# Squares added on GpSimd ahead of TensorE's sums, in the state-space mixer and in gated linear attention

## The chip, the cores and the metric

The kernel runs on one core of one Trainium2 chip. A core has five engines that run their own instruction streams and wait for each other on semaphores: TensorE (PE in the profile, with its weight loads as PEld), VectorE (DVE), ScalarE (ACT), GpSimd (POOL), and SyncE (SP), which issues the DMAs. The metric is the device time of one execution in microseconds, lower is better.

## The reference

Three layers on a sequence of 512 frames of 1024 channels, in float32. The first is a hybrid layer: one input projection feeds a gated delta rule (8 heads) and a state-space mixer (SSD, 16 heads in 2 groups). The outputs of both are joined and projected. The other two layers are an attention mixer and a gated linear attention mixer. Each of the three layers ends in a gated feed-forward network. What the change touches are two normalizations by the root mean square, one in each of two mixers:

```
# state-space mixer: y is gated, then normalized over the 512 channels of each of 2 groups
y = y.reshape(bsz, s, SSD_D) * jax.nn.silu(z_s.astype(f32))
y = rms_norm(y.reshape(bsz, s, SSD_GROUPS, SSD_D // SSD_GROUPS),
             ssd_norm_w.reshape(SSD_GROUPS, SSD_D // SSD_GROUPS))
...
# gated linear attention: o is normalized over the 256 channels of each of 4 heads, then gated
o = rms_norm_2(o, o_gain).reshape(b, s, GLA_VALUE_WIDTH).astype(h.dtype)
return (o * jax.nn.silu(r)) @ w_out
```

where `rms_norm` is `x * rsqrt(mean(x*x) + eps) * w`.

## The kernel before

Activations lie with channels on the 128 partitions and the 512 frames along the free dimension, so a tile is 128x512 and 1024 channels are 8 tiles. A **unit** is the product of 1024 input channels with 128 output channels: 8 steps of 3 matmuls each (24 matmuls of 128x512), as weights and activations are split into a high and a low part and the products high*high, high*low and low*high are added up in a PSUM bank (lines 256 to 258 in `multiply`; in the output projection of the first layer lines 2636 to 2638). The high part of a unit's weights is copied by ACT (`split_hi`, line 188), the low part is computed by DVE (`split_lo`, line 194), both a unit or two ahead of TensorE. SP loads raw weights as buffers come free.

The order of the work on each engine is written out by hand, function by function: `gla_act`, `gla_dve`, `gla_pool`, `gla_pe` for the attention, and `ssd_act`, `ssd_dve`, `ssd_pool`, `ssd_pe` for the state-space mixer. Each engine works through its list in order, and waits on semaphores.

A sum over channels is a sum over partitions, so TensorE makes it: a product with the 128x128 matrix of ones (`ones`), which adds up the 128 channels of a tile of squares, and puts the sum on every partition. Several tiles are added up in the same PSUM bank.

*State-space mixer.* For each of two groups, ACT squares four gated tiles (`gate_squares`, line 2328) into `sd_sq`, and `ssd_sums` (line 2502) adds them up with four products. The first group's sums stand between units 7 and 8 of the remaining projection (`rest_pe`). The second group's stand in `mix_pe`, after the second unit of the output projection (its input halves are `DH`, `DL` and `HH`, `HL`). ACT then takes the logarithm and the exponential (`gate`, lines 2332 and 2334), DVE normalizes (`normed`, line 2439), and ACT and DVE split the result into high and low (lines 2356, 2461). GpSimd prepares decay operands for the chunks (`u_of`, line 2476).

*Gated linear attention.* The attention itself interleaves with the units that compute the output gate `r` (the units `R0` to `R0 + 7`). After the last chunk ACT squares the eight tiles of the output (line 667), four behind gate unit 4 and four behind unit 5. TensorE adds them up in pairs, one pair a head (`head_sums`, line 880): heads 0 and 1 ahead of unit 6, heads 2 and 3 in its middle. ACT makes the roots (`head_rms`, lines 628 and 630), after a table load (line 162). DVE multiplies output, gain and gate (`gate`, line 762) and then by the root (`hn`, line 791). ACT copies the high part of that (`split_high`, line 694, tile `PH`), DVE subtracts it for the low part (`low`, line 767, tile `PL`). The output projection that follows (`project`) needs `PH` and `PL` tile by tile.

The adds on GpSimd that the kernel already has are `squares_pool` (line 346) and `later_pool` (line 374), each a chain of 128x512 adds into one tile. All such adds count on one semaphore, `sq_added`; the planning loop at the end of the program gives each stage its starting count as `c["add"]`.

Of the kernel before, what the change touches and what calls it, by code (L numbers as in the profile page):

```python
# [64 lines left out]
def program(nc, x_in, w8, w11, par_in, cst_in, small_in, out, plan):  # L65
    cols = columns()
    ctx = ExitStack()
    with ctx:
# [544 lines left out]
        def gla_act(act, c):  # L613
# [12 lines left out]
            def head_rms(h):  # L626
                act.wait_ge(g_sum, 2 * h + 2)
                nc.scalar.activation(gla_rs[h][:, :], bank[h][:, :], ACT.Ln, scale=1 / 256, bias=col("eps")).then_inc(g_ln, 1)
                act.wait_ge(g_ln, h + 1)
                nc.scalar.activation(gla_rs[h][:, :], gla_rs[h][:, :], ACT.Exp, scale=-0.5).then_inc(g_rs, 1)  # L630
# [28 lines left out]
            for j in range(2 * GH - 2):  # L659
                read(R0 + j, tile(gla_r, j), ACT.Silu)  # L660
                if 1 <= j <= GC // 2:
                    gla_o_act(act, 2 * j - 2)
                    gla_o_act(act, 2 * j - 1)
                if GC // 2 <= j < GC // 2 + 2:
                    act.wait_ge(g_ocopied, GC)
                    for k in range(4 * (j - GC // 2), 4 * (j - GC // 2) + 4):
                        nc.scalar.activation(gla_sq[k][:, :], tile(gla_o, k), ACT.Square).then_inc(g_sq, 1)
# [28 lines left out]
        def gla_dve(dve, c):  # L696
# [78 lines left out]
            for k in range(KD - 2):  # L775
                gate(k)
# [25 lines left out]
        def gla_pool(pool, c):  # L802
            pool.wait_ge(acc_read, c["t"] + 1)
            nc.gpsimd.memset(tile(gla_reset, 0), 1.0).then_inc(g_reset, 1)
            pool.wait_ge(g_reset, 1)
            nc.gpsimd.memset(tile(gla_reset, 0)[:, 0:S:CH], 0.0).then_inc(g_reset, 1)

# [6 lines left out]
        def gla_pe(pe, c):  # L814
# [62 lines left out]
            def head_sums(h):  # L877
                for k in range(2 * h, 2 * h + 2):
                    pe.wait_ge(g_sq, k + 1)
                    nc.tensor.matmul(bank[h][:, :], ones, gla_sq[k][:, :], start=k % 2 == 0, stop=k % 2 == 1).then_inc(g_sum, 1)  # L880
# [1420 lines left out]
        def ssd_act(act, c):  # L2301
# [21 lines left out]
            def gate_squares(g):  # L2323
                for k in range(4):
                    act.wait_ge(d_yg, 4 * g + k + 1)
                    if g:
                        act.wait_ge(d_sum, 4)
                    nc.scalar.activation(sd_sq[k][:, :], sd_x[g][k], ACT.Square).then_inc(d_sq, 1)

            def gate(g):  # L2330
                act.wait_ge(d_sum, 4 * g + 4)
                nc.scalar.activation(sd_t[:, :], bank[3][:, :], ACT.Ln, scale=1 / 512, bias=col("eps")).then_inc(d_ln, 1)
                act.wait_ge(d_ln, g + 1)
                nc.scalar.activation(sd_t[:, :], sd_t[:, :], ACT.Exp, scale=-0.5).then_inc(d_rs, 1)
# [135 lines left out]
        def ssd_pool(pool, c):  # L2470
# [7 lines left out]

            pool.wait_ge(g_o, NH)
            u_of(0, 0)  # L2480
            for g in range(2):
                for k in range(NC):
# [13 lines left out]
                    elif g == 0:  # L2496
                        u_of(1, 0)

        def ssd_sums(pe, g):
            for k in range(4):  # L2500
                pe.wait_ge(d_sq, 4 * g + k + 1)
                nc.tensor.matmul(bank[3][:, :], ones, sd_sq[k][:, :], start=k == 0, stop=k == 3).then_inc(d_sum, 1)

        def ssd_pe(pe, c):
# [76 lines left out]
            ssd_sums(pe, 0)  # L2581
# [43 lines left out]
        def mix_pe(pe, c):  # L2625
            for m, (k, h) in enumerate(MIX):
# [13 lines left out]
                if m == 1:  # L2640
                    ssd_sums(pe, 1)
# [44 lines left out]
        for at_, (kind, arg) in enumerate(plan):  # L2686
# [33 lines left out]
            elif kind == "gla":  # L2720
                stages.append((kind, arg, c, None))
                for key, more in (("u", 25), ("t", 25), ("w8", 25), ("scaled", 25), ("hn", KD), ("hh", KD), ("h", KD)):
                    n[key] += more
            elif kind == "l1":
                stages.append((kind, arg, c, None))
                for key, more in (("u", 53), ("t", 53), ("w8", 53), ("hh", 2 * KD), ("h", 2 * KD)):
                    n[key] += more
            elif kind == "project1":
                stages.append((kind, arg, c, at_ == len(plan) - 2))
# [251 lines left out]
```

## Time and profile before

| | |
|---|---|
| Median of 3 runs | 2153.03 us (2147.13 to 2154.74) |
| The profiled execution | 2149.57 us, of which its span is 2147.8 us |
| Mean granted clock of TensorE | 0.995 of full |
| TensorE busy | 2098.5 us (98%) |
| DVE, ACT, GpSimd busy | 1212.0 us (56%), 906.0 us (42%), 326.6 us (15%) |
| Chain that ended last | TensorE 92%, DVE 4%, ACT 2% |

The page shows the busy time of each engine and the chain of work that ended last: from the last instruction back, at each step, to what released it. The timeline and the waits then show single instructions, by their time from the start of the span. Records of matmuls overlap, since they are pipelined: the time that one takes from TensorE is the distance between starts, not its length. The granted clock is TensorE's, as a share of its full 2.4 GHz; half of it is 1.2 GHz.

### The profile page before, as it was taken

The page shows a single profiled execution, that of the slowest core. Times are in us where ns is not written, and L with a number is a line of the kernel's source. Part 1 is how long each engine was busy: PE and PEld are TensorE (multiplying, and loading weights), DVE is VectorE, ACT ScalarE, POOL GpSimd, SP SyncE. Part 2 cuts the span into 40 slices and gives each one's busy share as a digit, 9 for nine tenths or more (in the row PEclk, how much of TensorE's full clock was granted, in tenths as well). Part 3 has the DMA queues.
Part 4 walks back from the last instruction along what each step waited for, and adds up shares of the span by engine and source line. Part 5 has one row for each costly group of instructions (what it writes and reads, how often), then busy time and mean ns, then how long its engine had stood idle before and what let it go on. Part 6 is the DMA issues. An engine that isn't in the chain of part 4 may idle for free.

```text
span 2147.8 us, 26841 instructions
## 1 busy us (share of the span) xinstructions
PE 2098.5 (98%) x9776; PEld 1699.6 (79%) x9776; DVE 1212.0 (56%) x1663; ACT 906.0 (42%) x1282; POOL 326.6 (15%) x266
## 2 busy tenths in 40 slices
PE   6999999999999999999999999999999999999999
PEld 4778888878868888887766888888868878888887
DVE  5898755765366666225544566653354465666522
ACT  5883445434244444224564444442242354444411
POOL 0001221220112222001301122220000012222200
PEclk9999999999999999999999999999999999999999
DMA  7323222122212223222211232332222122222321
GB/s 235 94 75 96 82 77 71 49 69 73 95 67 94 93 96 120 95 82 67 69 40 49 89 98 98 98 114 94 86 69 88 60 73 94 98 98 97 115 95 66
DMA packets 81481, 188.96 MB, mean 88 GB/s; under 512 B 19824, under 2 KB 40432, under 8 KB 81392
## 3 DMA queue, kind: packets, MB, share of 16 engines
q1 hardware_dynamic: 81392, 187.75, 26.9%
q8 instruction: 59, 0.97, 0.2%
q14 instruction: 30, 0.25, 0.0%
HBM read 178.28 MB, written 9.44 MB: 87 GB/s over the span
## 4 chain that ended last, share of the span: by engine, by line
PE 92%; DVE 4%; ACT 2%; issue 1%; DMA 0%; POOL 0%; SPq 0%; DVEq 0%; ACTq 0%
PE acc L256 23%; PE acc L258 23%; PE acc L257 23%; PE bank L1248 1%; PE bank L232 1%; PE bank L1730 1%; PE bank L234 1%; PE bank L233 1%; PE acc L2636 1%; PE acc L2637 1%; PE acc L2638 1%; PE bank L2021 1%; PE bank L256 1%; PE bank L258 1%; PE bank L257 1%
## 5 line engine op out<-in xcount | busy, mean ns | idle before, releaser
L256 PE MATMUL acc<-HH,whi 128*128 128x512 f32 x1600 | 644.1, 403 | 6.8 <-DVE wlo L194 4.3
L258 PE MATMUL acc<-HH,wlo 128*128 128x512 f32 x1600 | 626.2, 391 | 0.0
L257 PE MATMUL acc<-HL,whi 128*128 128x512 f32 x1600 | 625.3, 391 | 0.0
L188 ACT ACTIVATE whi<-raw 128x1024 fp32r<-128x1024 f32 (+1 forms) x293 | 324.1, 1107 | 567.0 <-PE acc L258 537.7
L194 DVE TENSOR_TENSOR wlo<-raw,whi 128x1024 fp32r<-128x1024 f32 (+1 forms) x293 | 399.7, 1365 | 283.3 <-ACT whi L188 283.3
L256 PEld LDWEIGHTS acc<-HH,whi 128*128 128x128 f32 x1600 | 302.1, 189 | 73.8 <-DVE wlo L194 9.5
L258 PEld LDWEIGHTS acc<-HH,wlo 128*128 128x128 f32 x1600 | 301.5, 188 | 64.8
L257 PEld LDWEIGHTS acc<-HL,whi 128*128 128x128 f32 x1600 | 302.3, 189 | 62.5 <-issue 4.1
L256 PE MATMUL acc<-FH,whi 128*128 128x512 f32 x528 | 205.8, 390 | 0.0
L257 PE MATMUL acc<-FL,whi 128*128 128x512 f32 x528 | 205.4, 389 | 0.0
L258 PE MATMUL acc<-FH,wlo 128*128 128x512 f32 x528 | 205.4, 389 | 0.0
L391 DVE TENSOR_TENSOR acc<-acc,rs 128x512 f32<-128x512 f32 x150 | 104.8, 699 | 176.7 <-PE acc L258 176.7
L483 POOL TENSOR_TENSOR taps<-taps,taps 128x512 f32<-128x512 f32 x66 | 85.5, 1296 | 508.5 <-DVE taps L469 453.5
L448 ACT ACTIVATE FH<-taps 128x512 f32 (+1 forms) x66 | 41.7, 633 | 199.4 <-POOL taps L483 199.4
L256 PEld LDWEIGHTS acc<-FH,whi 128*128 128x128 f32 x528 | 99.1, 188 | 20.9 <-issue 0.2
L257 PEld LDWEIGHTS acc<-FL,whi 128*128 128x128 f32 x528 | 99.1, 188 | 20.9 <-issue 0.2
L258 PEld LDWEIGHTS acc<-FH,wlo 128*128 128x128 f32 x528 | 99.1, 188 | 20.5
L346 POOL TENSOR_TENSOR hn<-hn,sq 128x512 f32<-128x512 f32 x24 | 36.8, 1531 | 412.4 <-ACT sq L339 412.4
L469 DVE SCALAR_TENSOR_TENSOR taps<-acc,par,taps 128x510 f32<-128x510 f32 x117 | 87.6, 748 | 14.7 <-DVE taps L465 0.5
L488 POOL TENSOR_TENSOR FL<-taps,FH 128x512 f32 (+1 forms) x66 | 85.5, 1295 | 59.9 <-ACT FH L448 59.9
L439 ACT ACTIVATE taps<-acc,par 128x512 f32<-128x512 f32 x117 | 89.1, 762 | 0.6 <-DVE acc L391 0.6
L465 DVE SCALAR_TENSOR_TENSOR taps<-acc,par,taps 128x511 f32<-128x511 f32 x117 | 86.7, 741 | 0.0
(393 smaller groups left out, 2666.8 us busy)
## 6 DMA issues: line engine op xcount, KB each, us to landing
raw<-w SPq DMA_DIRECT2D x257, 512.0 KB, 3.5
raw<-w SPq DMA_DIRECT2D x48, 704.0 KB, 3.9
X<-x SPq DMA_DIRECT2D x4, 512.0 KB, 5.4
x_dram<-small SPq DMA_DIRECT2D x8, 256.0 KB, 4.3
xt_dram<-small SPq DMA_DIRECT2D x8, 256.0 KB, 3.7
a_dram<-l_am SPq DMA_DIRECT2D x8, 256.0 KB, 3.4
l_xt<-xt_dram SPq DMA_DIRECT2D x8, 256.0 KB, 3.3
l_x<-x_dram SPq DMA_DIRECT2D x8, 256.0 KB, 3.2
```

Source lines behind the costliest of these rows:

```text
L188: nc.scalar.activation(hi[:, 0:kt * P], raw[u % RAW][:, 0:kt * P], ACT.Copy).then_inc(w_hi_ready, 1)
L194: nc.vector.tensor_tensor(lo[:, 0:kt * P], raw[u % RAW][:, 0:kt * P], hi[:, 0:kt * P].bitcast(F32), ALU.subtract).then_inc(w_lo_ready, 1)
L256: nc.tensor.matmul(a[:, :], wh, tile(hi, k), start=start and k == 0, stop=False)
L257: nc.tensor.matmul(a[:, :], wh, tile(lo, k), start=False, stop=False)
L258: last = nc.tensor.matmul(a[:, :], wl, tile(hi, k), start=False, stop=stop and k == kt - 1)
L391: nc.vector.tensor_tensor(a[:, :], a[:, :], rs[:, :], ALU.mult).then_inc(scaled, 1)
L439: nc.scalar.activation(taps[j][:, :], a[:, :], ACT.Identity, scale=w(2), bias=w(3)).then_inc(tap_ready, 1)
L448: nc.scalar.activation(o, taps[j - 1][:, :], ACT.Copy).then_inc(fh_ready, 1)
L465: nc.vector.scalar_tensor_tensor(out=taps[j][:, 1:S], in0=a[:, 0:S - 1], scalar=w(1), in1=taps[j][:, 1:S], op0=ALU.mult, op1=ALU.add).then ...
L469: nc.vector.scalar_tensor_tensor(out=taps[j][:, 2:S], in0=a[:, 0:S - 2], scalar=w(0), in1=taps[j][:, 2:S], op0=ALU.mult, op1=ALU.add).then ...
L483: nc.gpsimd.tensor_tensor(taps[2 * b][:, :], taps[2 * b][:, :], taps[2 * b + 1][:, :], ALU.mult).then_inc(prod_ready, 1)
L488: nc.gpsimd.tensor_tensor(o, taps[2 * b][:, :], h.bitcast(F32), ALU.subtract).then_inc(f_ready, 1)
```

## The change

In both mixers GpSimd adds the squares ahead of TensorE's sums. In the state-space mixer three chained adds put a group's four squares into one tile, and TensorE makes one sum instead of four, for each of the two groups. In the attention one add for each head puts its two squares into one, and TensorE makes four sums instead of eight. There ACT now makes all eight squares behind gate unit 4, and DVE makes five of the products of output and gate there (`gate(0)` to `gate(4)`) and the sixth after unit 5's split, where all six stood before. In `ssd_pool` the adds of group 0 come ahead of the decay operands of the first chunk of group 1.

```diff
 # gla_act
             def head_rms(h):
-                act.wait_ge(g_sum, 2 * h + 2)
+                act.wait_ge(g_sum, h + 1)
...
-                if GC // 2 <= j < GC // 2 + 2:
+                if j == GC // 2:
                     act.wait_ge(g_ocopied, GC)
-                    for k in range(4 * (j - GC // 2), 4 * (j - GC // 2) + 4):
+                    for k in range(KD):
                         nc.scalar.activation(gla_sq[k][:, :], tile(gla_o, k), ACT.Square).then_inc(g_sq, 1)
 # gla_dve
                     state(2 * j + 1)
-            for k in range(KD - 2):
-                gate(k)
+                if j == GC // 2:
+                    for k in range(5):
+                        gate(k)
+            gate(5)
 # gla_pool
+            for h in range(GH):
+                pool.wait_ge(g_sq, 2 * h + 2)
+                nc.gpsimd.tensor_tensor(gla_sq[2 * h][:, :], gla_sq[2 * h][:, :], gla_sq[2 * h + 1][:, :],
+                                        ALU.add).then_inc(sq_added, 1)
 # gla_pe
             def head_sums(h):
-                for k in range(2 * h, 2 * h + 2):
-                    pe.wait_ge(g_sq, k + 1)
-                    nc.tensor.matmul(bank[h][:, :], ones, gla_sq[k][:, :], start=k % 2 == 0, stop=k % 2 == 1).then_inc(g_sum, 1)
+                pe.wait_ge(sq_added, c["add"] + h + 1)
+                nc.tensor.matmul(bank[h][:, :], ones, gla_sq[2 * h][:, :], start=True, stop=True).then_inc(g_sum, 1)
 # ssd_act
                     if g:
-                        act.wait_ge(d_sum, 4)
+                        act.wait_ge(d_sum, 1)
...
             def gate(g):
-                act.wait_ge(d_sum, 4 * g + 4)
+                act.wait_ge(d_sum, g + 1)
 # ssd_pool
+            def squares_of(g):
+                for k in range(1, 4):
+                    pool.wait_ge(d_sq, 4 * g + k + 1)
+                    if k > 1:
+                        pool.wait_ge(sq_added, c["add"] + 3 * g + k - 1)
+                    nc.gpsimd.tensor_tensor(sd_sq[0][:, :], sd_sq[0][:, :], sd_sq[k][:, :], ALU.add).then_inc(sq_added, 1)
...
                     elif g == 0:
+                        squares_of(0)
                         u_of(1, 0)
-
-        def ssd_sums(pe, g):
-            for k in range(4):
-                pe.wait_ge(d_sq, 4 * g + k + 1)
-                nc.tensor.matmul(bank[3][:, :], ones, sd_sq[k][:, :], start=k == 0, stop=k == 3).then_inc(d_sum, 1)
+            squares_of(1)
+
+        def ssd_sums(pe, c, g):
+            pe.wait_ge(sq_added, c["add"] + 3 * g + 3)
+            nc.tensor.matmul(bank[3][:, :], ones, sd_sq[0][:, :], start=True, stop=True).then_inc(d_sum, 1)
 # the planning loop
-                for key, more in (("u", 25), ("t", 25), ("w8", 25), ("scaled", 25), ("hn", KD), ("hh", KD), ("h", KD)):
+                for key, more in (("u", 25), ("t", 25), ("w8", 25), ("scaled", 25), ("hn", KD), ("hh", KD), ("h", KD), ("add", GH)):
...
-                for key, more in (("u", 53), ("t", 53), ("w8", 53), ("hh", 2 * KD), ("h", 2 * KD)):
+                for key, more in (("u", 53), ("t", 53), ("w8", 53), ("hh", 2 * KD), ("h", 2 * KD), ("add", 6)):
```

How the instructions then stand, at three places. On TensorE at the first group's sums of the state-space mixer (`sd_sq` are the squares, `cst` holds the ones; the units before and after are lines 256 to 258), before:

```order
L257 MATMUL acc<-HL,whi_58 128x512
L258 MATMUL acc<-HH,wlo_60 128x512
L2502 MATMUL bank<-sd_sq_202,cst 128x512 [waits ssd_sq_ready]
L2502 MATMUL bank<-sd_sq_203,cst 128x512 [waits ssd_sq_ready]
L2502 MATMUL bank<-sd_sq_204,cst 128x512 [waits ssd_sq_ready]
L2502 MATMUL bank<-sd_sq_205,cst 128x512 [waits ssd_sq_ready]
L256 MATMUL acc<-HH,whi_57 128x512 [waits acc_read,w_lo_ready]
```

and in the changed kernel:

```order
L257 MATMUL acc<-HL,whi_58 128x512
L258 MATMUL acc<-HH,wlo_60 128x512
L2515 MATMUL bank<-sd_sq_202,cst 128x512 [waits sq_added]
L256 MATMUL acc<-HH,whi_57 128x512 [waits acc_read,w_lo_ready]
L257 MATMUL acc<-HL,whi_57 128x512
```

One sum stands where four stood, and it waits for GpSimd's adds instead of ACT's squares.

On ACT in the attention, from the last copies of the output (line 687) to the first root, before:

```order
L687 ACTIVATE gla_o<-bank 128x8x64 [waits gla_o_done] x2
L667 ACTIVATE gla_sq_111<-gla_o 128x512 [waits gla_o_copied]
L667 ACTIVATE gla_sq_112<-gla_o 128x512
L667 ACTIVATE gla_sq_113<-gla_o 128x512
L667 ACTIVATE gla_sq_114<-gla_o 128x512
L188 ACTIVATE whi_57<-raw_53 128x1024 [waits unit_done,raw_in0]
L622 ACTIVATE gla_r<-acc 128x512 [waits scaled]
L667 ACTIVATE gla_sq_115<-gla_o 128x512 [waits gla_o_copied]
L667 ACTIVATE gla_sq_116<-gla_o 128x512
L667 ACTIVATE gla_sq_117<-gla_o 128x512
L667 ACTIVATE gla_sq_118<-gla_o 128x512
L162 ACT_TABLE_LOAD
```

and in the changed kernel:

```order
L667 ACTIVATE gla_sq_114<-gla_o 128x512
L667 ACTIVATE gla_sq_115<-gla_o 128x512
L667 ACTIVATE gla_sq_116<-gla_o 128x512
L667 ACTIVATE gla_sq_117<-gla_o 128x512
L667 ACTIVATE gla_sq_118<-gla_o 128x512
L188 ACTIVATE whi_57<-raw_53 128x1024 [waits unit_done,raw_in0]
L622 ACTIVATE gla_r<-acc 128x512 [waits scaled]
L162 ACT_TABLE_LOAD
L628 ACTIVATE gla_rs_119<-bank,par 128x512 [waits gla_sum_done]
```

The last four squares moved ahead of the split of weights and the read of gate unit 5, and the table load follows that read.

On DVE in the same place (line 391 scales a unit's result), before:

```order
L194 TENSOR_TENSOR wlo_60<-raw_56,whi_58 128x1024 [waits w_hi_ready]
L391 TENSOR_TENSOR acc<-acc,rs 128x512 [waits unit_done]
L194 TENSOR_TENSOR wlo_59<-raw_53,whi_57 128x1024 [waits w_hi_ready]
L762 SCALAR_TENSOR_TENSOR gla_o<-gla_o,par,gla_r 128x512 [waits acc_read,gla_sq_ready] x6
L791 TENSOR_TENSOR hn_66<-gla_o,gla_rs_119 128x512 [waits gla_o_normed,gla_rs_ready]
```

and in the changed kernel:

```order
L194 TENSOR_TENSOR wlo_60<-raw_56,whi_58 128x1024 [waits w_hi_ready]
L762 SCALAR_TENSOR_TENSOR gla_o<-gla_o,par,gla_r 128x512 [waits acc_read,gla_sq_ready] x5
L391 TENSOR_TENSOR acc<-acc,rs 128x512 [waits unit_done]
L194 TENSOR_TENSOR wlo_59<-raw_53,whi_57 128x1024 [waits w_hi_ready]
L762 SCALAR_TENSOR_TENSOR gla_o<-gla_o,par,gla_r 128x512 [waits acc_read,gla_sq_ready]
L793 TENSOR_TENSOR hn_66<-gla_o,gla_rs_119 128x512 [waits gla_o_normed,gla_rs_ready]
```

Five of the six products moved ahead of the scale of gate unit 5.

## Rows read from the trace of the kernel before

**Rows 1.** The page: busy time and share of TensorE; the chain that ended last, by engine

```profile
PE 2098.5 (98%) x9776; PEld 1699.6 (79%) x9776; DVE 1212.0 (56%) x1663; ACT 906.0 (42%) x1282; POOL 326.6 (15%) x266
...
PE 92%; DVE 4%; ACT 2%; issue 1%; DMA 0%; POOL 0%; SPq 0%; DVEq 0%; ACTq 0%
```

**Rows 2.** Line 880: count, duration in ns (min/median/max), first and last start

```profile
L880 PE MATMUL bank<-gla_sq,cst x16: 590/592/592, 1717.5 to 1726.7; 128*128 128x512 f32 x16
```

**Rows 3.** Timeline, SSD's first group: start, us, engine, line, operation [idle before <-releaser]

```profile
424.14 1.15 ACT L2328 ACTIVATE sd_sq<-conv_out 128x512 f32<-128x512 f32 x2
425.20 1.14 ACT L2328 ACTIVATE sd_sq<-sd_x_rest 128x512 f32<-128x512 f32 x2
...
426.26 3.59 PE L2502 MATMUL bank<-sd_sq,cst 128*128 128x512 f32 x8
...
429.92 0.39 PE L257 MATMUL acc<-HL,whi 128*128 128x512 f32 x1
...
427.63 1.23 DVE L194 TENSOR_TENSOR wlo<-raw,whi 128x1024 fp32r<-128x1024 f32 x1 [1.53 <-ACT whi L188]
```

**Rows 4.** Adds on GpSimd and DVE: timeline rows, and two lines' durations in ns

```profile
614.09 4.91 POOL L374 TENSOR_TENSOR squares<-squares 128x512 f32<-128x512 f32 x3 [30.85 <-ACT squares L324]
614.99 1.50 DVE L194 TENSOR_TENSOR wlo<-raw,whi 128x1024 fp32r<-128x1024 f32 x1 [0.71 <-ACT whi L188]
...
L346 POOL TENSOR_TENSOR hn<-hn,sq x24: 1294/1590/1864, 880.9 to 1781.6; 128x512 f32<-128x512 f32 x24
...
L409 DVE TENSOR_TENSOR X<-X,hn x16: 682/684/694, 597.0 to 989.9; 128x512 f32<-128x512 f32 x16
...
448.51 2.04 POOL L2476 TENSOR_TENSOR sd_u<-t_ld,cst 128x512 f32<-128x512 f32 x2 [42.21 <-PE bank L2512]
```

**Rows 5.** TensorE's waits from 420 to 560: us in total, times, longest

```profile
PE bank L2560 <- DVE sd_xdt L2377: 1.8, 1, 1.8
PE bank L2541 <- ACT sd_x_second L2295: 1.3, 1, 1.3
```

**Rows 6.** Windows: length, busy PE, PEld, DVE, ACT, POOL, then clock, DMA share, GB/s

```profile
226.10:229.60 3.50, 0.01 (x1) 0.04 (x1) 2.28 (x6) 0.18 (x1) 0.00 (x0) 1.00 0.50 145
229.60:236.00 6.40, 6.40 (x45) 5.88 (x45) 3.62 (x6) 2.70 (x4) 3.53 (x2) 1.00 0.63 142
631.80:635.00 3.20, 0.03 (x1) 0.00 (x0) 3.17 (x5) 1.94 (x3) 0.55 (x1) 0.87 0.00 0
635.00:641.00 6.00, 5.99 (x14) 4.72 (x15) 3.50 (x5) 2.41 (x4) 2.57 (x2) 0.50 0.25 87
1743.00:1747.00 4.00, 3.91 (x10) 3.09 (x11) 2.09 (x4) 2.45 (x4) 0.00 (x0) 0.57 0.39 131
```

**Rows 7.** Timeline, SSD's second group

```profile
506.02 2.44 ACT L2328 ACTIVATE sd_sq<-sd_x_second 128x512 f32<-128x512 f32 x4 [0.21 <-DVE sd_x_second L2434]
...
512.34 3.59 PE L2502 MATMUL bank<-sd_sq,cst 128*128 128x512 f32 x8
...
516.00 0.39 PE L2637 MATMUL bank<-DL,whi 128*128 128x512 f32 x1
...
512.95 2.36 DVE L194 TENSOR_TENSOR wlo<-raw,whi 128x1024 fp32r<-128x1024 f32 x2 [1.44 <-ACT whi L188]
```

**Rows 8.** Timeline of ACT and DVE, attention, around the squares

```profile
1712.79 2.19 ACT L667 ACTIVATE gla_sq<-gla_o 128x512 f32<-128x512 f32 x4
1717.79 1.06 ACT L188 ACTIVATE whi<-raw 128x1024 fp32r<-128x1024 f32 x1 [2.80 <-PE acc L258]
...
1717.71 0.70 DVE L391 TENSOR_TENSOR acc<-acc,rs 128x512 f32<-128x512 f32 x1 [6.67 <-PE acc L258]
...
1720.02 4.05 DVE L762 SCALAR_TENSOR_TENSOR gla_o<-gla_o,par,gla_r 128x512 f32<-128x512 f32 x6
```

**Rows 9.** TensorE's wait behind the attention; a piece of the chain of work

```profile
PE acc L256 <- DVE PL L767: 2.9, 1, 2.9
...
1719.33 2.08 ACT gla_sq L667 x4
```

More of the change, by code:

```diff
@@ L2580, in ssd_pe @@
             rest_pe(pe, c, 7)
-            ssd_sums(pe, 0)
+            ssd_sums(pe, c, 0)
             for k in range(8, 11):
@@ L2640, in mix_pe @@
                 if m == 1:
-                    ssd_sums(pe, 1)
+                    ssd_sums(pe, c["l1"], 1)
                 if m == len(MIX) - 2:
@@ L2725, in program @@
                 stages.append((kind, arg, c, None))
-                for key, more in (("u", 53), ("t", 53), ("w8", 53), ("hh", 2 * KD), ("h", 2 * KD)):
+                for key, more in (("u", 53), ("t", 53), ("w8", 53), ("hh", 2 * KD), ("h", 2 * KD), ("add", 6)):
                     n[key] += more
             elif kind == "project1":
+                c["l1"] = stages[-1][2]
                 stages.append((kind, arg, c, at_ == len(plan) - 2))
```

## The prediction

> **What bounds the kernel now.** I read the page first: its busy shares and the chain that ended last [rows 1]. TensorE is busy for 98% of the span and is 92% of the chain, so an edit is worth what it takes from TensorE's time where TensorE never waits, and otherwise what it takes from the wait that ends last there. Next I read the instructions that the change touches [rows 2]: one sum, a product with the 128x128 ones, stands as two matmul records, so the 8 sums of each mixer are 16 records. Then I read the timeline around the four places where they stand, because the record's length (592 ns) is not what it costs. The first block of SSD runs from 426.26 to where the next unit's first matmul truly begins; that record is drawn long, so I take the start of the second (429.92) less one step of 0.23, which is 429.69 [rows 3]. That is 3.43 us for 8 records: 0.43 us a record, 0.86 us a sum. The other three blocks are drawn just alike. Ten of sixteen sums go, 8.6 us of TensorE. What has to be read place by place is what TensorE, ACT or DVE waits for then.
>
> **SSD, first group.** Now the squares end at about 424.7, 425.3, 425.8 and 426.3, and the sums start at 426.26, just as the last arrives: no wait [rows 3]. In the changed kernel the one sum stands at the same place of TensorE's order, but waits for three chained adds on GpSimd, which can begin only at 425.38 (the second square, plus 0.08). The nearest row is three chained adds of the same shape with one weight split beside them on DVE: 4.91 us [rows 4]; here too one such split comes (427.63). So the adds end at 430.3, the sum at 431.2, and the next unit starts 1.5 us later than now (429.69): the new wait of 4.0 us eats more than the 2.57 us of three sums removed. Everything behind the sum in TensorE's order, unit 8 first, waits with it; none of it can go ahead. Bounds: adds of 1.29 us, the shortest of their kind [rows 4] (3.9 for three: 0.5 us later than now), and adds of 1.86, the longest (5.6: 2.2 later). I take 1.5, from the row with the same chain and the same neighbour. No later wait gives it back: up to 560 TensorE has two more, of 1.3 and 1.8 us [rows 5], and both are for ACT and DVE work that begins with TensorE's own units, so they move along.
>
> An add of this shape, both inputs in SBUF, takes DVE 0.68 us at the median [rows 4], and GpSimd 1.29 and more. The Trainium skill (GPSIMD Engine Reference, 4.1 Engine selection) advises against this placement: an elementwise add belongs on VectorE, and GpSimd is about twice as slow with two inputs. Taken as twice 0.68, three adds would be an estimated 4.1 us and the loss here 0.7 us, against 1.5 from the measured chain; the sum below uses the chain.
>
> **The clock behind that wait.** The granted clock tells what a long wait may cost. TensorE stood 2.9 us ahead of 1743.1 [rows 9], and then the clock was at a mean of 0.57 for 4.0 us, the lower level of 1.2 GHz for most of it: 0.43 x 4.0 = 1.7 us of work lost [rows 6]. Ahead of 635.0 it stood 3.2 us, and the clock was 0.50 for 6.0 us: 3.0 us lost. But ahead of 229.6 it stood 3.5 us and the clock stayed at 1.00 (2.4 GHz). The new wait of 4.0 us is longer than all three and comes, as the first two, behind units of 128x512 products without a gap. I take 1.7, bounds 0 and 3.0.
>
> **SSD, second group.** Now the block starts at 512.34 and the next unit at 516.00 - 0.23 = 515.77 [rows 7]. The second of the four squares ends near 507.25, so the adds may run from 507.3 and by the same 4.91 us end at 512.2, just in time; by adds of 1.86, at 512.9. Either way the sum is over by 513.2 to 513.8. But then something else is late: the low half of the weights of that next unit, the first of the two splits of DVE at 512.95 (2.36 us for two, so the first ends at 514.1) [rows 7]. TensorE starts at 514.2, and the gain is 1.55 of the 2.57 us. Bounds: 2.6 if the splits were not late, 1.2 if GpSimd slows them as in rows 4 (1.50 for 1.23). The gated halves that follow are wanted only two units later.
>
> **Gated linear attention.** Here two blocks of four sums become two of two, 3.43 us less on TensorE. The adds have room: the second square ends near 1713.9, two adds of up to 1.86 end by 1717.7, and TensorE wants the second at 1717.5 + 0.86 = 1718.4; the last two are done by 1721.5 and wanted from about 1722. What ends last is not TensorE, however. It ends this stage with a wait of 2.9 us, up to 1743.09, for the last low half of the mixer's output, PL [rows 9]. The chain behind that goes back through ACT and DVE, link by link with gaps of hundredths of a microsecond, to ACT's four squares at 1719.33, 2.08 us long [rows 9]. These are what the change takes out: they move ahead of ACT's split, into its idle 2.80 us before 1717.79 (four squares take 2.19) [rows 8], and end at 1717.2. So the table load, the roots, the normed tiles and PL all come 2.1 us sooner. The sums do not hold them: two are done by 1719.4, and the first root would start at 1720.6. TensorE itself comes 3.4 us sooner, so its wait grows from 2.9 to 4.2 us, and the stage gains 2.1 us, not 3.4. Bounds: 3.4, if DVE's part of the chain shortened too, and 1.0, if the second head's adds or the gates hold up the first root. The low clock behind the wait is there already (1.7 us); I leave it, with bounds of -1.7 and +1.3 from the same two other rows.
>
> **Edits with no cost of their own.** Five gates come ahead of DVE's scale at 1717.71. DVE idles 6.67 us before that [rows 8], and five gates at 4.05 / 6 = 0.68 us take 3.4 from about 1713.4; with 0.28 more for each of the two adds beside them, as the split of rows 4 shows (1.50 for 1.23), 4.0, up to 1717.4. They were no bound where they stood: gates and first root ended together at 1724.1, so without this move they would have become the next thing late, by the 2.1 us. GpSimd's decay operands for the second group now come behind the first group's adds, at about 430.3 to 432.8; they are wanted at 448.5, in a stretch where GpSimd idles 42 us [rows 4]. No DMA is issued or moved: the SP queue's order is unchanged, and its transfers are released by splits.
>
> **The sum.** +1.5 (first wait) + 1.7 (its clock) - 1.55 (second group) - 2.1 (attention) = -0.45 us. Against the profiled execution's own time of 2149.57 (a span of 2147.8 and 1.8 around it) that is 2149.1. That execution lies 3.46 below the median of the three runs shown, 2153.03; on the scale of the median the forecast is **2152.6 us**, no change. Below 0.5%, or 10.8 us, a measurement of this kernel cannot be told from no change.
>
> **Rivals.**
> 1. All ten sums are gained and no wait takes their place: -8.6, 2144.4 us. For it, TensorE's 98%. Against it, the start of the adds in rows 3 and the chain in rows 9. Chance 0.06.
> 2. The clock does not fall at the first group, as ahead of 229.6: -2.15, 2150.9 us. Chance 0.2. The Trainium skill (TensorE: Matmul & The Clock Gate, Why this matters for your kernels) warns that idle gaps throw TensorE back to half rate; by it this rival falls away; behind two of the three waits of rows 6 the trace agrees.
> 3. Slower: the first group's wait is followed by a low clock as long as that behind 635.0. That happens if the whole unit after the wait still runs at 1.2 GHz; it costs 3.0 instead of 1.7 there, and decides once that stretch exceeds some 4.3 us (1.7 + 0.45 = 2.15 us lost). With the adds at their slow end (2.2) it gives 2.2 + 3.0 - 1.55 - 2.1 = +1.55, 2154.6 us. For it, the wait is longer than any of rows 6. Against it, only one of three rows does this. Chance 0.22.
> 4. The gates and squares do not really come sooner, since ACT or DVE is held by something else there: the attention gains 0 and the result is +1.65, 2154.7 us. Against it, the idle 2.80 and 6.67 us of rows 8. Chance 0.05.
>
> The forecast itself has 0.45, and 0.02 is left for what I don't see. None of these reaches 10.8 us: even all bounds on the slow side give 2.2 + 3.0 - 1.2 - 1.0 + 1.3 = +4.3. The range takes in rivals 2 to 4 and the bounds, and the 7.6 us by which the three runs differ: **2147 to 2157 us**. Rival 1 lies outside. Faster by over 0.5%: 0.02; within: 0.95; slower: 0.03.
>
> **What would show it.** Right: in the timeline, one sum near 430.3 with TensorE idle some 4 us before it, three adds on GpSimd of 4 to 5 us in all, then matmuls 0.43 instead of 0.23 us apart for some 3 to 4 us; in the second group DVE's split, not GpSimd, as TensorE's releaser; in the attention TensorE's last wait at 4 us and PL 2.1 us sooner relative to the end of the sixth output-gate unit. Wrong: no idle TensorE ahead of the first group's sum; a wait for GpSimd at the attention's sums, which my times exclude by 0.5 us; or a span that differs by more than 5 us with these waits as forecast, which would put the time elsewhere.

## The result, and the profile after

| | before | after |
|---|---|---|
| Median | 2152.25 us (2145.78 to 2154.74, 19 runs) | 2156.98 us (2152.59 to 2159.85, 19 runs) |
| The profiled execution | 2149.57 us, span 2147.8 | 2154.46 us, span 2152.7 |

The ratio is 1.0025, interval [1.0016, 1.0033]: 4.7 us slower. That is less than the 0.5% that was called no change, but the interval lies wholly on the slower side. The forecast was 0.45 us faster.

The page of the changed kernel has 20 matmul records fewer than [rows 1], as ten sums went, and TensorE's share of the chain fell from 92 to 90%:

```profile
PE 2095.2 (97%) x9756; PEld 1698.3 (79%) x9756; DVE 1219.4 (57%) x1663; ACT 906.0 (42%) x1282; POOL 340.5 (16%) x276
...
PE 90%; DVE 5%; ACT 3%; issue 1%; DMA 0%; POOL 0%; SPq 0%; DVEq 0%; ACTq 0%; POOLq 0%
```

TensorE's busy time fell by 3.3 us, and its waits grew by more. From 420 to 560 they are (total, times, longest):

```profile
PE bank L2515 <- POOL sd_sq L2489: 3.9, 1, 3.9
PE bank L2573 <- DVE sd_xdt L2382: 1.8, 1, 1.8
PE bank L2554 <- ACT sd_x_second L2300: 1.3, 1, 1.3
PE bank L2649 <- DVE wlo L194: 1.2, 1, 1.2
```

**SSD, first group**, in the timeline after (compare [rows 3]):

```profile
427.05 1.16 ACT L2333 ACTIVATE sd_sq<-conv_out 128x512 f32<-128x512 f32 x2
428.10 1.14 ACT L2333 ACTIVATE sd_sq<-sd_x_rest 128x512 f32<-128x512 f32 x2
428.28 4.90 POOL L2489 TENSOR_TENSOR sd_sq<-sd_sq,sd_sq 128x512 f32<-128x512 f32 x3 [24.05 <-ACT sd_sq L2333]
...
430.53 1.52 DVE L194 TENSOR_TENSOR wlo<-raw,whi 128x1024 fp32r<-128x1024 f32 x1 [1.53 <-ACT whi L188]
...
433.23 1.65 PE L2515 MATMUL bank<-sd_sq,cst 128*128 128x512 f32 x2 [3.90 <-POOL sd_sq L2489]
...
435.10 0.63 PE L257 MATMUL acc<-HL,whi 128*128 128x512 f32 x1
435.53 0.63 PE L258 MATMUL acc<-HH,wlo 128*128 128x512 f32 x1
```

The adds begin with the second square, and TensorE stands 3.9 us for them. Behind the wait its matmuls are 0.43 us apart instead of 0.23, at a granted clock of 0.59 (windows before, behind, and further on; columns as in [rows 6]):

```profile
427.00:433.00 6.00, 2.33 (x11) 1.59 (x9) 4.36 (x6) 3.96 (x7) 4.43 (x3) 1.00 0.25 87
433.00:437.20 4.20, 3.97 (x9) 2.65 (x10) 2.15 (x4) 2.24 (x3) 2.17 (x3) 0.59 0.39 125
437.20:441.00 3.80, 3.80 (x18) 3.13 (x17) 1.84 (x3) 1.00 (x2) 0.00 (x0) 1.00 0.01 4
```

The squares start 2.91 us later than before (the clock fell at 229 in this execution, far ahead of the edit), and ACT's first operation on a unit further on (the read of the same unit's sum), at 447.29 before, lies at 453.44, 6.15 later. The difference, 3.2 us, is the price of this group: 1.5 for the wait and 1.7 for the clock, to the tenth what the prediction took.

**SSD, second group** (compare [rows 7]). The squares come at 513.86, 7.84 us later than before:

```profile
515.17 5.23 POOL L2489 TENSOR_TENSOR sd_sq<-sd_sq,sd_sq 128x512 f32<-128x512 f32 x3 [19.95 <-ACT sd_sq L2333]
...
516.85 2.40 DVE L2466 TENSOR_TENSOR HL<-conv_out,HH 128x512 fp32r<-128x512 f32 x2 [1.22 <-ACT HH L2361]
519.17 2.38 DVE L2466 TENSOR_TENSOR HL<-sd_x_rest,HH 128x512 fp32r<-128x512 f32 x2
521.47 2.35 DVE L194 TENSOR_TENSOR wlo<-raw,whi 128x1024 fp32r<-128x1024 f32 x2
...
522.74 0.50 PE L2649 MATMUL bank<-DH,whi 128*128 128x512 f32 x1 [1.16 <-DVE wlo L194]
523.08 0.40 PE L2650 MATMUL bank<-DL,whi 128*128 128x512 f32 x1
```

Before, the same two pairs of subtractions took:

```profile
509.02 1.29 DVE L2461 TENSOR_TENSOR HL<-conv_out,HH 128x512 fp32r<-128x512 f32 x2 [1.22 <-ACT HH L2356]
510.23 1.29 DVE L2461 TENSOR_TENSOR HL<-sd_x_rest,HH 128x512 fp32r<-128x512 f32 x2
```

Beside GpSimd's adds each pair takes 2.4 us instead of 1.29, and pushes the split that TensorE waits for back with it. The unit's second matmul stands at 523.08 instead of 516.00 [rows 7], 7.08 us later; the squares were 7.84 later, so the group gains 0.8 us.

**Gated linear attention** (compare [rows 8, 9]):

```profile
1717.02 4.28 ACT L667 ACTIVATE gla_sq<-gla_o 128x512 f32<-128x512 f32 x8
...
1717.68 7.54 DVE L762 SCALAR_TENSOR_TENSOR gla_o<-gla_o,par,gla_r 128x512 f32<-128x512 f32 x5 [2.42 <-ACT gla_sq L667]
...
1718.25 6.43 POOL L811 TENSOR_TENSOR gla_sq<-gla_sq,gla_sq 128x512 f32<-128x512 f32 x4 [143.38 <-ACT gla_sq L667]
...
1725.15 0.69 DVE L391 TENSOR_TENSOR acc<-acc,rs 128x512 f32<-128x512 f32 x1
...
1725.87 0.60 ACT L622 ACTIVATE gla_r<-acc 128x512 f32<-128x512 f32 x1 [2.80 <-DVE acc L391]
...
1748.14 0.80 PE L256 MATMUL acc<-PH,whi 128*128 128x512 f32 x1 [3.71 <-DVE PL L767]
```

Before, the last of these stood at:

```profile
1743.09 0.50 PE L256 MATMUL acc<-PH,whi 128*128 128x512 f32 x1 [2.86 <-DVE PL L767]
```

TensorE's waits there in the changed kernel (total, times, longest):

```profile
PE acc L256 <- DVE PL L767: 4.1, 2, 3.7
PE acc L256 <- DVE wlo L194: 2.3, 1, 2.3
```

The five gates take 7.54 us, and DVE comes to the scale of the sixth output-gate unit about 3 us late; ACT idles 2.80 us for that scale, and the roots stand behind it. The squares were 4.23 us later than before, and the unit behind the last PL starts at 1748.14 instead of 1743.09, 5.05 later. The stage loses 0.8 us where 2.1 were to be gained. The last wait of some 4 us that the prediction named as a sign of being right did come (3.7), but it says nothing of the stage: PL itself is 0.8 us later, and 2.3 us of another wait, for a split of weights, stand ahead of it.

So by the profiles the three edits give +3.2 - 0.8 + 0.8 = +3.2 us. The two executions differ by 4.9; the rest is half-clock stretches elsewhere, which come and go from run to run. For the runs I split each time into **clock work**, (1 - granted clock) x span, and the rest (the clock is given to 0.001, some 2 us a run, so only means over many runs count). "Before" here is the 35 runs made beside the first experiments.

| us, means | time | clock work | rest |
|---|---|---|---|
| before (35 runs) | 2150.7 | 12.8 | 2137.8 |
| after (19) | 2156.4 | 16.4 | 2139.9 |
| SSD part alone (12) | 2155.3 | 16.5 | 2138.8 |
| SSD part, wait filled with products (12) | 2151.0 | 11.5 | 2139.5 |
| attention part alone (12) | 2151.8 | 13.3 | 2138.5 |
| attention, squares and gates early, no adds on GpSimd (12) | 2149.0 | 11.1 | 2137.9 |
| attention part, gates late (12) | 2149.5 | 11.8 | 2137.6 |
| SSD part, adds of first group on DVE (12) | 2152.2 | 14.7 | 2137.5 |
| SSD part, first sum later (10) | 2145.0 | 9.4 | 2135.5 |
| the same, and half of the attention's adds (5) | 2142.5 | 9.4 | 2133.1 |
| the same, second group reordered (5) | 2141.8 | 8.6 | 2133.3 |

The change costs 2.1 us of the rest and 3.6 of clock work. The clock work has a standard error of 0.4 us for the 35 runs and of 0.7 to 1.0 for the rows of 12 and 19. The 19 runs before in the table of the result have a mean of 2151.4, 0.7 above these 35; their clocks are not on record, so up to 0.7 of the 5.7 us can be the batch.

### The profile page after: what moved, and what is told of

Same layout as the page of the kernel before. It is cut to its first block, busy times and chain, and to the rows that moved or that the text cites. A ratio compares the mean times of both kernels' runs of the same rounds, so it can differ in the third digit from the quotient of the medians.

```text
span 2152.7 us, 26815 instructions
## 1 busy us (share of the span) xinstructions
PE 2095.2 (97%) x9756; PEld 1698.3 (79%) x9756; DVE 1219.4 (57%) x1663; ACT 906.0 (42%) x1282; POOL 340.5 (16%) x276
## 4 chain that ended last, share of the span: by engine, by line
PE 90%; DVE 5%; ACT 3%; issue 1%; DMA 0%; POOL 0%; SPq 0%; DVEq 0%; ACTq 0%; POOLq 0%
PE acc L256 23%; PE acc L258 23%; PE acc L257 23%; PE bank L1253 1%; PE bank L232 1%; PE bank L1735 1%; PE bank L234 1%; PE bank L233 1%; PE bank L2026 1%; PE acc L2650 1%; PE acc L2649 1%; PE acc L2651 1%; DVE wlo L194 1%; PE bank L256 1%; PE bank L258 1%
## 5 line engine op out<-in xcount | busy, mean ns | idle before, releaser
L469 DVE SCALAR_TENSOR_TENSOR taps<-acc,par,taps 128x510 f32<-128x510 f32 x117 | 87.6, 748 | 14.7 <-DVE taps L465 0.5
L568 DVE TENSOR_TENSOR X<-X,acc 128x512 f32<-128x512 f32 (+1 forms) x32 | 22.0, 687 | 104.7 <-PE acc L258 104.7
```

The source lines that it names most:

```text
L469: nc.vector.scalar_tensor_tensor(out=taps[j][:, 2:S], in0=a[:, 0:S - 2], scalar=w(0), in1=taps[j][:, 2:S], op0=ALU.mult, op1=ALU.add).then ...
```

## The experiments

### Each part alone

The first takes only the edits of the state-space mixer, the second only those of the attention.

> Only the state-space mixer's part of the change. Theory (the loss is a wait for GpSimd's chain at the first group, with the half clock behind it, and DVE held up by GpSimd at the second): the first group costs 3.2 us again (a wait of 3.9, then about 3.5 us at a granted clock of 0.5), the second gains 0.9, together +2.4 us against the kernel before, and nothing moves in the attention. Rival (the mixer's part is a gain, as the removed sums are 5.1 us, and the attention makes the whole loss): 2 to 5 us faster than before.

Measured: 2156.21 us against 2149.91, ratio 1.0019 [1.0008, 1.0029]. TensorE's waits from 420 to 560:

```profile
PE bank L2510 <- POOL sd_sq L2484: 3.9, 1, 3.9
...
PE bank L2644 <- DVE wlo L194: 1.2, 1, 1.2
```

The adds take 4.90 and 5.23 us, and the attention is as before. Expected were 2.4 us more; the mean is 4.7 us up, 3.7 of them clock work.

> Only the attention's part of the change. Theory (DVE's products, which read two operands from SBUF, and GpSimd's adds hold each other up, so unit 5's scale is late): the five products take 7.5 us again, PL's last tile lets TensorE go 0.8 us later than before by the timeline, and the time is 0 to 1.5 us above the kernel before. Rival (the attention's part is sound and was disturbed by what came earlier): the products take under 4.5 us and the time is 2 us below before.

Measured: 2151.5 us against 2149.91, ratio 1.0001 [0.9992, 1.0011].

```profile
1717.93 7.54 DVE L762 SCALAR_TENSOR_TENSOR gla_o<-gla_o,par,gla_r 128x512 f32<-128x512 f32 x5 [2.42 <-ACT gla_sq L667]
1718.50 6.43 POOL L811 TENSOR_TENSOR gla_sq<-gla_sq,gla_sq 128x512 f32<-128x512 f32 x4 [143.37 <-ACT gla_sq L667]
```

The squares are 4.48 us later than before and the start behind the last PL 5.30 (1748.39): the stage loses 0.8 again. The SSD part carries the loss, most of it by the clock; the attention part gives nothing of what it was to give.

### The attention: what holds the gates

Three kernels on top of the attention part alone: without the adds on GpSimd (TensorE makes all eight sums, squares and gates stay early), with the adds but the gates at their old place, and with everything as in the change, but the second operand of the five early gates read from a PSUM bank instead of SBUF. That bank holds something else, so this kernel leaves out the output gate of five tiles; only its times are of use.

```
# without the adds
-            for h in range(GH):
-                pool.wait_ge(g_sq, 2 * h + 2)
-                nc.gpsimd.tensor_tensor(gla_sq[2 * h][:, :], gla_sq[2 * h][:, :], gla_sq[2 * h + 1][:, :],
...
# gates at the old place
-                if j == GC // 2:
-                    for k in range(5):
-                        gate(k)
-            gate(5)
+            for k in range(KD - 2):
+                gate(k)
...
# operand in PSUM
-                                               in1=tile(gla_r, k), ...
+                                               in1=tile(gla_r, k) if k >= 5 else bank[4][:, :], ...
```

> Only the eight squares and the five products sooner, no adds on GpSimd, TensorE makes its eight sums as before. Theory (GpSimd beside DVE is what made the products slow): five products take 3.4 to 3.8 us, unit 5's scale comes on time, and PL and TensorE's last start of the stage come 2.1 us sooner than before: 2 us faster. Rival (the products are slow because they follow ACT's squares one by one, or read what ACT reads): they take over 6 us here too, without GpSimd, and the time is that of before or above.

> The attention's part with the eight squares sooner and GpSimd's adds, but all six products where they stood before. Theory: the adds are over (about 5.3 us for four, as nothing reads two operands from SBUF on DVE beside them until the split of weights) before the products begin, so the products take 4.1 us as before, end as late as before, and the stage gains 0.3 to 0.8 us; the time is 0 to 1 us below before. Rival (the adds are slow by themselves, some 1.6 us each whatever DVE does): four take 6.4 us here too.

> The attention's part of the change, but the five early products take their gate from a PSUM bank instead of the gate tile in SBUF, so that they read one operand from SBUF and one from PSUM; the output gate of five tiles is left out by that. Theory (GpSimd and DVE hold each other up over a second operand in SBUF): the five products take 3.5 to 4.2 us beside GpSimd, the four adds 5.0 to 5.4, and PL's last tile and TensorE's start behind it come 2 us sooner against the squares than before. Rival (any DVE instruction that writes or reads SBUF is slowed by GpSimd, or the adds by ACT's squares): the five products stay above 6 us and the adds at 6.4.

Measured: without the adds 2148.61 us, ratio 0.9987 [0.9978, 0.9995]; with late gates 2148.83, 0.9993 [0.9983, 1.0003]; with the PSUM operand one run of 2148.52 beside 2151.41. The intervals are about as wide as the differences, and the 1.6 us by which the mean without adds lies lower is clock work in the table, not rest; so the profile decides. The gates without the adds, and then gates and adds with the operand in PSUM:

```profile
1716.53 3.40 DVE L762 SCALAR_TENSOR_TENSOR gla_o<-gla_o,par,gla_r 128x512 f32<-128x512 f32 x5 [2.42 <-ACT gla_sq L667]
```

```profile
1713.91 4.28 ACT L667 ACTIVATE gla_sq<-gla_o 128x512 f32<-128x512 f32 x8
...
1714.58 3.38 DVE L762 SCALAR_TENSOR_TENSOR gla_o<-gla_o,par,bank 128x512 f32<-128x512 f32 x5 [2.42 <-ACT gla_sq L667]
...
1715.14 5.03 POOL L811 TENSOR_TENSOR gla_sq<-gla_sq,gla_sq 128x512 f32<-128x512 f32 x4 [143.40 <-ACT gla_sq L667]
...
1742.12 0.79 PE L256 MATMUL acc<-PH,whi 128*128 128x512 f32 x1 [3.69 <-DVE PL L767]
```

| squares early, and: | five gates | four adds | stage against before |
|---|---|---|---|
| gates early, adds on GpSimd (as changed) | 7.54 | 6.43 | +0.8 |
| gates early, no adds | 3.40 | none | -0.65 |
| gates late (six), adds on GpSimd | 4.06 | 5.02 | -0.4 |
| gates early from PSUM, adds on GpSimd | 3.38 | 5.03 | -2.1 |

(The stage is the shift of the start behind the last PL less that of the squares, each against the profile before: 1743.09 and 1712.79.) Gates and adds side by side in time don't slow each other if the gate reads one operand from PSUM; with both in SBUF they take 7.54 us together, of the 8.4 that 3.40 and 5.03 make one behind the other. So what collides is the second SBUF operand, and hardly any of it runs side by side. With it out of the way the stage gains the 2.1 us of the prediction. That the adds are slow by themselves is out as well: beside no gates four take 5.02 us.

Without the adds I had expected 2.1 too, and that was a miss: TensorE still makes eight sums, and the third root waits for them. The stage gains 0.65.

```profile
ACT gla_rs L628 <- PE bank L882: 1.3, 1, 1.3
```

### The SSD mixer: the clock behind the wait

On top of the SSD part alone, 14 products that nothing reads fill TensorE's wait ahead of the first group's sum.

```
+            if g == 0:
+                pe.wait_ge(d_sq, 4)
+                busy(bank[3], HH, 14)
             pe.wait_ge(sq_added, c["add"] + 3 * g + 3)
```

> The state-space mixer's part of the change, with 14 products on TensorE that nobody reads in the wait ahead of the first group's sum (3.2 us of work within the wait of 3.9). Theory (the wait costs its length and then a clock at half rate): the sum stands where it stood, at GpSimd's last add, but the granted clock stays at 1.00 behind it, so the first group costs 1.5 instead of 3.2 us and the time is 1.7 us (1 to 3) below that of the mixer's part alone. Rival (the half clock comes by its own, at some point of each run, whatever TensorE does in this wait): the clock falls behind the sum here too, and both take the same time.

Measured: 2150.67 us against 2151.41, ratio 1.0002 [0.9992, 1.0011], where the SSD part alone has 1.0019.

```profile
430.23 3.47 PE L221 MATMUL bank<-HH 128*128 128x512 f32 x14
...
434.22 1.13 PE L2513 MATMUL bank<-sd_sq,cst 128*128 128x512 f32 x2 [0.52 <-POOL sd_sq L2484]
```

and the windows of the wait and behind it:

```profile
429.00:434.00 5.00, 4.70 (x20) 3.27 (x18) 3.39 (x5) 2.91 (x5) 4.50 (x3) 1.00 0.25 93
434.00:438.50 4.50, 4.28 (x17) 3.21 (x18) 2.95 (x5) 3.06 (x4) 2.16 (x3) 1.00 0.37 120
```

The sum still comes with the adds, and useless work saves 4.3 us in the mean (1.7, at most 3, were expected): the clock stays at 1.00, and the clock work of the runs is 5 us below that of the SSD part alone. The idle time, not the later order, costs the clock.

### The SSD mixer: two places for the first group's adds

One kernel leaves them on GpSimd and moves the sum behind unit 8, with ACT's and DVE's work on its result behind their work on unit 8. The other leaves the sum where it is and has DVE make the three adds, between unit 6's taps (DVE's multiply-adds of a convolution, on the unit's result) and unit 7's split.

```
# sum behind unit 8 (TensorE's list; ACT's and DVE's likewise)
             rest_pe(pe, c, 7)
+            rest_pe(pe, c, 8)
             ssd_sums(pe, c, 0)
-            for k in range(8, 11):
+            for k in range(9, 11):
...
# adds on DVE
+            for k in range(1, 4):
+                dve.wait_ge(d_sq, k + 1)
...
+                nc.vector.tensor_tensor(sd_sq[0][:, :], sd_sq[0][:, :], sd_sq[k][:, :], ALU.add).then_inc(sq_added, 1)
```

> The state-space mixer's part, with the first group's sum one unit later on TensorE, and with it ACT's root behind the read of unit 8 and DVE's normalization behind unit 8's taps. Theory (only the place of the sum is at fault): GpSimd's adds, some 4.9 us, lie beside unit 8 (5.45 us), TensorE waits for nothing, the first group gains 2.6 us and the second 0.9: 3.5 us faster than before. Rival (the root and the normalization were on time only there, so the wait moves to a split or the read of a later unit): TensorE waits over 1 us within the four units that follow, and the gain is below 1.5 us.

> The SSD part of the change alone, but the three adds of the first group stand on VectorE, between unit 6's taps and unit 7's split; the second group's stay on GpSimd. Theory (the first group's 3.9 us wait is GpSimd's time for three chained adds, and VectorE does such an add in about 0.68 us with GpSimd idle): the adds take 2.0 to 2.2 us, TensorE waits 1.9 to 2.0 us for them instead of 3.9, its clock stays up behind the wait or falls for less, and the next unit starts 0.6 us sooner than in the kernel before; about 1.5 us under the kernel before, 4 us or more under the run with the SSD part alone. Rival (VectorE is then late for unit 7's split and taps, by the 2 us that the adds take): the wait moves one unit on, the sum of the waits stays at 3.5 us or more, and the time is that of the SSD part alone.

Measured, sum behind unit 8: 2144.6 us, ratio 0.9973 [0.9964, 0.9983]. The adds take 4.96 us beside unit 8, and no wait stands at the group:

```profile
424.71 4.96 POOL L2487 TENSOR_TENSOR sd_sq<-sd_sq,sd_sq 128x512 f32<-128x512 f32 x3 [24.05 <-ACT sd_sq L2328]
...
431.14 1.02 PE L2513 MATMUL bank<-sd_sq,cst 128*128 128x512 f32 x2
```

The theory had 3.5 us, 2.6 from the first group and 0.9 from the second. The waits bear it out: in the profile of the next kernel (same first group, clock at 1.00 from 425 to 506 as before) the two groups' squares start 79.35 us apart instead of 81.88, 2.5 less, and the second group gains 0.8 here. In the table the rest fell by 2.3 us. That the time fell by more than 3.5 is owed to 3.4 us of clock work, which nothing forecast.

Measured, adds on DVE: 2152.59 us against 2150.56, ratio 1.0005 [0.9995, 1.0015]. In the timeline:

```profile
428.45 2.27 DVE L2454 TENSOR_TENSOR sd_sq<-sd_sq,sd_sq 128x512 f32<-128x512 f32 x3
...
430.77 1.13 PE L2514 MATMUL bank<-sd_sq,cst 128*128 128x512 f32 x2 [1.92 <-DVE sd_sq L2454]
```

and the window behind the wait:

```profile
431.00:436.00 5.00, 5.00 (x21) 3.77 (x21) 4.93 (x8) 3.23 (x4) 0.00 (x0) 1.00 0.34 110
```

The wait halves to 1.9 us, the clock behind it stays up, and unit 8 starts 0.4 us sooner after the squares than before, as its theory had it (0.6). DVE was not late for unit 7. Against the SSD part alone the mean is 3.2 us lower, less than the 4 expected. Against the kernel before, the 1.5 us expected don't show in the time: beside the 17 runs made with it the rest is 0.8 us lower and the clock work 2.1 higher, within what the interval of 2 us either way leaves open. So that a wait of 1.9 us costs no clock is shown by one profile, not by the runs.

### Towards a version that gains

On top of the late first sum: squares and gates early, but GpSimd adds only heads 2 and 3, behind the fifth gate, and TensorE sums heads 0 and 1 from two tiles each. Then, on top of that, the second SSD group's order: ACT splits the next unit's weights right behind the squares, and DVE takes their low half ahead of its own remaining work.

```
# GpSimd in the attention
+            pool.wait_ge(g_on, 5)
+            for h in range(2, GH):
...
# second group, DVE (ACT likewise)
+            split_lo(dve, c["u"] + 55, None, 0, KD)
...
-            for m in range(2):
-                split_lo(dve, c["u"] + 53 + m + 2, None, 0, KD)
+            split_lo(dve, c["u"] + 56, None, 0, KD)
```

> The previous kernel, and in the attention the eight squares and five products sooner, but GpSimd adds only for heads 2 and 3, and begins when the five products are done; TensorE sums heads 0 and 1 from their two tiles each. Theory (GpSimd and DVE must not read together): the products take 3.4 us, the two adds 2.6 to 3.2, TensorE's third sum comes in time for the root, and TensorE's last start of the stage comes 1.5 to 2 us sooner; with 3.5 from the mixer it is 5 us faster than before. Rival (the third root still waits for TensorE, as without any adds, where it waited 1.3 us): the attention gains 0.7 us again, and 4.2 in all.

> Everything of the run with the late first sum and half of the attention's adds stays; in the SSD stage's second group ScalarE's split of the next unit is put right behind the group's squares, and VectorE takes the split of the low parts ahead of the group's remaining low part and normalization. Theory (TensorE waits there 1.2 us for VectorE's split, which comes late because the adds on GpSimd slow the two subtractions ahead of it from 1.29 to 2.4 us): TensorE no longer waits for VectorE's split behind the second group's sum, only some 0.3 us for GpSimd's adds, and the second group gains about 2.3 us against the kernel before instead of 0.9; the time is 1.4 us under that of the run it builds on, about 6.5 us under the kernel before, and whatever the clock gives. Rival (the split now lies beside the adds itself and takes 1.5 instead of 1.2 us, and the low part and normalization that are pushed back are late for units 3 and 4): TensorE waits one or two units later for as long, and less than 0.5 us is gained.

Measured, half of the adds: 2142.83 us, ratio 0.9962 [0.9949, 0.9976]. The gates take 3.40 us, and the stage gains 1.5 us. With the reordered group as well: 2142.47, ratio 0.9961 [0.9948, 0.9974]. Of TensorE's waits at the second group this is left:

```profile
PE bank L2525 <- POOL sd_sq L2499: 0.2, 1, 0.2
```

From the squares to the next unit's second matmul it is 7.85 us (504.95 to 512.80) instead of 9.98: the gain is 2.1 us, against 0.8 in the change; 2.3 was expected. But the table shows nothing of the further 1.4 us between these two kernels, whose 5 runs each were on different chips, so for the reordering alone only the wait is shown, not the time (each against the kernel before beside it, the means are 8.4 and 9.1 us lower). Both beat the kernel before by some 8 us and the changed one by some 14; of the 8, some 5 us are rest, that is waits and sums, and over 3 are clock work that is not explained.

## Why the prediction was wrong

- **First SSD group, +1.5 and its clock, +1.7.** Right in the profile: 3.2 us, with the 3.9 us wait, three adds of 4.90 and matmuls 0.43 apart. The row with the same chain and the same neighbour [rows 4] gave the length to a hundredth.
- **The clock over the runs.** Mis-sized. The term stood for one stretch, and the runs give +3.6 (whole change) and +3.7 (SSD part alone). Filling the wait takes away 5.0, more than that whole excess. The prediction read what a wait costs from single stretches of one execution. The wait ahead of 229.6, behind which the clock stayed up [rows 6], was such a chance: in the profiles of the eleven other kernels here the same wait (3.45 to 3.69 us long) has the clock fall. One more low stretch can stand behind the new one: ahead of 475 the clock was 0.66 for 5 us in the profile after, and up before and with the wait filled. But the profiles of kernels that leave SSD alone show such a stretch there too, in three of four cases besides the kernel before. Where the other 2 us arise is not settled.
- **Second group, -1.55.** It gained 0.8, below even the bound of 1.2. The releaser was DVE's split as forecast, but the bound counted only the split itself as slowed, and not the four subtractions ahead of it on DVE, which lie beside the adds. This step was mis-sized as well: the term was half as large.
- **Attention, -2.1.** This is the step that failed: "with 0.28 more for each of the two adds beside them ... 4.0". It took DVE's delay per add from one split in [rows 4]. That split was one instruction beside three adds, so its 0.28 us is the delay of one DVE instruction, not the price of an add; and the lengthening of the adds was left out. Five gates beside four adds take 7.54 us. The loss of 0.8 lies outside the bounds (-3.4 to -1.0). All the rest of that term held: with the collision away the stage gains 2.1.
- **The sum.** -0.45 was forecast, +4.7 came, less than the 0.5% called no change, but the forecast direction and size were wrong. Attention accounts for 2.9 of the 5.2, the second group for 0.8, the clock for 1.9 (in all 5.6). Nearest came rival 4, the gates not really sooner, which had 0.05 and the wrong cause: DVE was idle there indeed, but not fast. Rival 3, the longer low clock, had the right direction for the runs. They came together. That the median, 2156.98, still lies inside the range is luck: +4.7 is more than the +4.3 that the prediction gave for all its bounds on the slow side, and it fits only because the 19 runs before have a median 0.8 us below that of the three from which the range was drawn.

The slow split of [rows 4], the slow subtractions and the slow gates fit one mechanism; only for the gates was it tested, by moving an operand. Where DVE has two operands in SBUF and GpSimd adds from SBUF, the two take turns: three adds are 3.8 us alone (5.03 for four), a split 1.2, together 5.0, and 4.90 was measured, in [rows 4] and after. At the second group three adds and four subtractions make 3.8 + 2.6 = 6.4, and they take 6.4 (515.17 to 521.55). The taps, which read one operand from PSUM, are not slowed; in the changed kernel:

```profile
431.98 2.31 DVE L2290 SCALAR_TENSOR_TENSOR sd_b_c<-acc,par,sd_b_c 128x511 f32<-128x511 f32 x3
```

These stand beside the third add and the decay operands behind it; before, three of them take the same 2.31 us with GpSimd idle.

Read so, [rows 4] would have said 8.4 us for gates and adds. The rule was at hand in the Trainium skill (SBUF — State Buffer, SBUF: two separate sides): GpSimd and a VectorE operation with two SBUF inputs hold a shared pair of ports as an exclusive lock for a whole instruction. This trace agrees with it: 7.54 us with both operands in SBUF, 3.38 with one in PSUM; of the 8.4 us that gates and adds make one behind the other, 0.9 did run side by side.

## What to carry to other kernels

Work taken off TensorE and put on GpSimd is paid for twice: by its own length ahead of a waiting TensorE, and by every DVE instruction with two SBUF operands that lies beside it, so add both lengths instead of a small surcharge. If TensorE has to wait some 4 us for such work, first look for a unit to put in front of the wait (here 5.9 us less time than before in the mean, more than half of them clock work that was not forecast, where the same adds at the old place cost 4.7). Adds that lie beside no such DVE instruction can stay on GpSimd. And a clock read behind one wait in one profile is one throw: look at several executions before it goes into a sum.

## What the runs showed of the hardware

- DVE and GpSimd on SBUF operands take turns nearly wholly. A gate is 0.68 us alone and 1.51 beside adds; an add is 1.26 alone and 1.61 beside gates; a subtraction 0.65 and 1.2. With one of DVE's operands in PSUM both run at full speed.
- A wait of 3.9 us was followed by the 1.2 GHz level for most of some 4 us, in both profiles that have it (granted clock 0.59 over 4.2 us and 0.62 over 4.5). One of 1.9 at the same place was not, nor was the same wait filled with 14 products that nothing reads, in one profile each; for the filled wait the runs agree (clock work 11.5 instead of 16.5).
- The clock work of a run varies more than many an edit is worth: the 19 runs after go from 2152.6 to 2159.85 us. The low stretches appear at the same few places: of the twelve profiles, all have one between 160 and 185, eleven each near 229, 640 and 1745, eight near 470 and four near 1590. Why the kernels with the late first sum lose 3.4 us less to the clock than the kernel before, which has no wait at that place either, is open.
